# Stick-breaking attention over prompt and pages: the prompt head's value products placed ahead of the next page scores, the page scores' transposes behind the page values

**Profiler page.** One profiled execution on the slowest core, in us unless ns is written; L12 is line 12 of the kernel. 1 busy time (PEld: TensorE's weight loads), 2 busy tenths in 40 slices (PEclk: granted clock), 3 DMA queues, 4 the chain that ended last, 5 costly groups with the idle time before them and its releaser, 6 DMA issues.

```text
span 1735.3 us, 31324 instructions
## 1 busy us (share of the span) xinstructions
PE 1631.7 (94%) x12350; PEld 1459.8 (84%) x12350; DVE 881.3 (51%) x1536; ACT 591.9 (34%) x945; POOL 91.2 (5%) x168
## 2 busy tenths in 40 slices
PE   6899998999989999999999799988799999999996
PEld 6799985444479999999999789975599999999995
DVE  4544554556637544444446646755437444444445
ACT  4222223454435322332225433333236222223324
POOL 0000001324300000000000000000000000000000
PEclk9999999999989999999999898997799999999998
DMA  4312118889752222222222211232111222222221
GB/s 170 122 53 95 61 59 299 287 327 353 258 194 96 73 74 97 97 73 74 95 97 82 72 54 50 80 116 98 60 49 64 83 98 74 73 95 97 73 73 54
DMA packets 50521, 195.13 MB, mean 112 GB/s; under 512 B 7325, under 2 KB 9534, under 8 KB 36610
## 3 DMA queue, kind: packets, MB, share of 16 engines
q1 hardware_dynamic: 35938, 139.49, 22.7%
q0 software_dynamic: 14496, 54.41, 8.3%
HBM read 182.19 MB, written 11.68 MB: 112 GB/s over the span
## 4 chain that ended last, share of the span: by engine, by line
PE 82%; DVE 7%; ACT 3%; DMA 3%; issue 3%; SPq 2%; POOLq 0%; POOL 0%; DVEq 0%; ACTq 0%
PE ps L307 22%; PE ps L309 22%; PE ps L308 21%; DMA kbuf<-in_k_cache_dram 3%; SPq L1290 2%; PE ps L1311 2%; ACT whi L292 1%; DVE wlo L296 1%; PE ps L1338 1%; PE ps L2066 1%; PE ps L2051 1%; PE ps L2060 1%; PE ps L1546 1%; PE ps L2074 1%; PE ps L1504 1%
## 5 line engine op out<-in xcount | busy, mean ns | idle before, releaser
L307 PE MATMUL ps<-xhi,whi 128*128 128x280 f32 x2112 | 627.9, 297 | 29.7 <-DVE wlo L296 17.5
L309 PE MATMUL ps<-xhi,wlo 128*128 128x280 f32 x2112 | 620.6, 294 | 0.0
L308 PE MATMUL ps<-xlo,whi 128*128 128x280 f32 x2112 | 620.0, 294 | 0.0
L307 PEld LDWEIGHTS ps<-xhi,whi 128*128 128x128 f32 x2112 | 403.3, 191 | 37.1 <-DVE wlo L296 19.4
L308 PEld LDWEIGHTS ps<-xlo,whi 128*128 128x128 f32 x2112 | 402.9, 191 | 0.5
L309 PEld LDWEIGHTS ps<-xhi,wlo 128*128 128x128 f32 x2112 | 402.7, 191 | 0.0
L296 DVE TENSOR_TENSOR wlo<-raw,whi 128x2048 fp32r<-128x2048 f32 x98 | 224.5, 2291 | 211.3 <-ACT whi L292 210.7
L292 ACT ACTIVATE whi<-raw 128x2048 fp32r<-128x2048 f32 x97 | 185.4, 1912 | 403.3 <-PE ps L309 402.4
L307 PE MATMUL ps<-dhi,whi 128*128 128x280 f32 x1024 | 300.5, 293 | 5.0 <-DVE wlo L296 4.6
L309 PE MATMUL ps<-dhi,wlo 128*128 128x280 f32 x1024 | 300.2, 293 | 0.0
L308 PE MATMUL ps<-dlo,whi 128*128 128x280 f32 x1024 | 299.2, 292 | 0.0
(11 more groups left out here) (397 smaller groups left out, 1479.6 us busy)
## 6 DMA issues: line engine op xcount, KB each, us to landing
raw<-in_weights_dram SPq DMA_DIRECT2D x98, 1024.0 KB, 4.8
kbuf<-in_k_cache_dram SPq DMA_DIRECT2D x128, 256.0 KB, 5.2
vbuf<-in_v_cache_dram POOLq DMA_DIRECT2D x128, 256.0 KB, 8.3
s0b<-in_gla_in_dram POOLq DMA_DIRECT2D x4, 1024.0 KB, 5.1
out_dram<-s0b POOLq DMA_DIRECT2D x4, 1024.0 KB, 4.1
hT<-in_x_dram SPq DMA_DIRECT2D x2, 1120.0 KB, 8.3
out_dram<-pj POOLq DMA_DIRECT2D x2, 1120.0 KB, 9.4
hT<-in_x_dram POOLq DMA_DIRECT2D x2, 1120.0 KB, 14.2
```

The source lines that it names most:

```text
L307: pe.matmul(out, whi[:, par, t, :], hi, start=first, stop=False)
L308: pe.matmul(out, whi[:, par, t, :], lo, start=False, stop=False)
L309: return pe.matmul(out, wlo[:, par, t, :], hi, start=False, stop=last)
```

**Timings so far.**

| | before |
|---|---|
| median of 3 runs | 1742.26 us |
| profiled execution, its own time | 1736.93 us |
| its span | 1735.3 us |
| PE busy | 1631.7 us (94%) |
| DVE busy | 881.3 us (51%) |
| ACT busy | 591.9 us (34%) |
| in the stretch from 310 to 490 us, which holds the attention: PE busy | 173.59 of 180 us |
| the same stretch: DMA | 0.88 busy, 323 GB/s |
| the same stretch: granted TensorE clock | 0.99 of full speed |

**Task.**

```python
z = jnp.einsum('bthd,bshd->bhts', q, k) * (DH_B ** -0.5) + bias
log_stay = jnp.where(mask, jax.nn.log_sigmoid(-z), 0.0)
after = lax.cumsum(log_stay, axis=3, reverse=True)
after = jnp.concatenate([after[..., 1:], jnp.zeros_like(after[..., :1])], axis=-1)
w = jnp.where(mask, jnp.exp(jax.nn.log_sigmoid(z) + after), 0.0)
return jnp.einsum('bhts,bshd->bthd', w, v)
...
# decode: 16 pages of 128 tokens for each of the 8 sequences
k_past = cache_sb_k[e][page_table].reshape(DB, -1, H_B, DH_B)
v_past = cache_sb_v[e][page_table].reshape(DB, -1, H_B, DH_B)
```

**Patch.** In PE's step, `pv_prompt_pe` moves ahead of `qk_pe`, and `tr_pe` moves behind `pv_pe`. In ACT's step, `psoft_meta_act` moves ahead of `page_z_act`. DVE's order, the first turn and all buffers stay.

```diff
@@ attn_pe, step @@
                 if u == 2:
                     values_pe(pe, i, u)
+                pv_prompt_pe(pe, i, u)
                 if not last:
                     qk_pe(pe, i, u + 1)
-                pv_prompt_pe(pe, i, u)
+                pv_pe(pe, i, u)
                 if not last:
                     tr_pe(pe, i, u + 1)
-                pv_pe(pe, i, u)
             later_turns(pe, step)
@@ attn_act, step @@
                     psoft_act(act, i, u + 1)
+                    psoft_meta_act(act, i, u + 1)
                     page_z_act(act, i, u + 1)
-                    psoft_meta_act(act, i, u + 1)
                     page_act(act, i, u + 1)
```

**Predicted.** PE, nearly always busy, and in every second turn the page scores' wait for keys were taken as bounds. Copy waits (+3 us) and earlier value loads (0 to +1) summed to +3 to +4 us: 1745.5 us, range 1738 to 1755.

**After the run.** Change in run time: +0.89%.

The changed kernel takes 1751.36 us, the median of 22 runs (1741.74 to 1765.71), against 1738.92 us for the kernel before in 22 runs of its own (1724.38 to 1745.37). The ratio is 1.0089, with a 95% interval of 1.0066 to 1.0111: slower by 12.4 us by the medians and by some 15 us by the ratio. A ratio is taken over the fast runs of each kernel alone; of all the runs told here only two, of the nine with the page value products moved up alone, were slow ones. The profiled execution of the changed kernel took 1760.1 us, so it shows more of the loss than the median has.

The account below looks back on a forecast made before the run.

Parts of the forecast that it names:

- the direction: Whole kernel: slower by over 0.2%, chance 0.45; within 0.2% had 0.37, faster by over 0.2% had 0.18.
- the key wait isn't filled: Keys' loop: the same products stand between one page score and the next, so scores and key release only move later together.
- PE stands about 1 us for the value copies, three times: Prompt products right behind the value transposes, in three steps with new values: PE waits for DVE's copy, +3 us.
- slack for the later transposes: DVE and ACT: the later transposes act on these engines, which have slack to spare; no size given.
- The earlier release of the prompt's buffer `sp`: DVE and ACT: the earlier release acts on these engines, which have slack to spare; no size given.
- the earlier value loads: Keys' loop: value loads begin some 4 us sooner, keys land 0 to 2 us later; -3 to +8 us, middle 0 to +1.

**Why the prediction was right on the direction and the range, and where its sum was off.**

The change was forecast at 1745.5 us, 3 to 4 us slower, in a range of 1738 to 1755; it measured 1751.36 against 1738.92 us, a ratio of 1.0089. The direction came out right for the smaller part of the reason: the 3 to 4 us of the forecast were VectorE's copies of the values, and the bulk of the loss came from a term that the sum put at about nothing. That the time lay within the range is owed to its width, and in part to luck.

The main cause: with the prompt products out of the way, the page value products follow the page scores at once, so the next values are asked for 1.5 us after the page scores end, not 5.5. Keys and values then share the transfer engines from the start, a key page takes a median of 9.9 us to land and not 4.9, and the page scores wait 16.3 us for keys over the attention, where they waited 5.8. With the value loads alone held back to about their old place, the order otherwise unchanged, the ratio fell from 1.0089 (1.0066 to 1.0111) to 1.0023 (0.9996 to 1.0051); with half the bytes of each value page the waits for keys fell to 0.6 us, and the attention took 172.24 us, 15.7 less than the changed kernel's. The Trainium skill, in the page "DMA: Bandwidth & Descriptors", section "Queues, rings and completion order", says that each DMA engine goes round the queues that have work for it, a packet at a time; the trace agrees as far as it shows, with the key pages' 9.9 us beside the value pages' 9.2 where it was 4.9 beside 9.0.

Point by point:

- The step that the key wait isn't filled, and that the page scores and the release of the keys only move later together, was right. Moving the prompt products ahead of the page scores put work in front of the wait, and took the same work away behind it. The wait didn't shrink: in the changed order with the value loads held back it was 8.2 us, and 5.8 before the change.
- The step that PE stands about 1 us for the value copies, three times, was right: three waits of 1.06 us, 3.2 us in all. The prompt products used to have the page scores in front of them, and those covered VectorE's copies.
- The step that VectorE and ScalarE have slack for the later transposes was right: with the late transposes and ScalarE's order alone the kernel took 1733.67 us, ratio 0.9993 (0.9962 to 1.0024). The earlier release of the prompt's buffer `sp` was not tried by itself.
- The term of the sum that was mis-sized is the earlier value loads. They were put at -3 to +8 us, with a middle of 0 to +1, on the argument that a turn's 8.4 MB would land about 1 us sooner, and the keys 0 to 2 us later. The waits for keys grew by 10.5 us in the profiled execution (16.3 against 5.8). The gain in rate wasn't there. It was read from the 253 GB/s put down to the keys alone, over a stretch that begins 4 us before the keys are asked for; in the 12 us from the page scores' end the transfers moved 332 GB/s before and 339 after, and in one turn before they ran at 382 to 408 GB/s for 14 us on end. The bytes of a turn need some 21 us in any case (8.4 MB at 395 GB/s, an estimate). What counts is not when all bytes land but when the keys do, and they lost their head start: from the page scores' end to the last key it took 24.3 us where it had taken 22.4. In the other turns the keys had been in time before (page scores start 20.6 us after the last ones end); there they now land 3 us late or more, for in all five turns the page scores went on only 23.6 to 25.3 us after the last ones ended. That made five turns wait, not every second one. And since both loads are now through at about the same time, the transfers stand still while the page scores run (0 GB/s from 392.37 to 394.37 us), which in every second turn before they didn't.
- A term was left out: TensorE's clock. Behind some of the waits the granted clock fell from 2.4 GHz to its lower level, 1.2 GHz, and the products that follow ran slower. This took about 5 us of the 18.75 in the profiled execution: 1.7 us each in two turns, in which 25 page score products took 4.89 us and not 3.19 (granted clock 0.60 over the stretch), and 1.3 us in the last turn, whose last prompt and page products began 6.33 us apart and not 5.02 (0.53, and 0.67 before).

Together: 10.5 us (keys) + 3.2 (copies) + 4.7 (clock) is 18.4 of the 18.75 us by which the attention was longer. The profiled execution was 8.7 us above the changed kernel's median, so that the shares at the median are smaller, in proportions that no run here tells. With the value loads held back the ratio of 1.0023 that is left fits the wait for the copies, but its interval reaches below 1, and its one profiled execution had some 7 us of lower clock besides. Between that kernel and the changed one lie 0.0066, some 11 us (an estimate from the two ratios): more than the +8 us at which the term of the value loads ended.

**What to carry to other kernels.**

Where transfers of two kinds together fill the transfer engines (here 382 to 408 GB/s) and only one of them is waited for, the start of the other is part of the schedule: a reorder that frees its buffer sooner takes bandwidth from the one that is on the chain. Before moving work in an engine's program order, look at which buffers come free sooner, which queue that starts, and what it will share the engines with. And moving work from behind a wait to ahead of it fills nothing when the wait's own release hangs on what follows it; go once round the loop first. Here two load loops that were brought into step also ended in step, and then nothing moved while the buffers were being read.

**What the runs showed that was not expected.**

A wait on PE of only 1.06 us, for the copies of the values, was in some steps followed by a stretch at the lower of the clock's two levels, and in others not. In the run with the value loads held back, the same eight prompt products took 4.09, 4.12 and 2.42 us behind the same wait; with half of each value page they took 4.12, 4.12 and 4.11 us. The granted clock over the first and the third of the run with the loads held back:

```profile
356.40:360.40 4.00, 4.00 (x9) 2.20 (x8) 0.00 (x0) 3.94 (x4) 0.00 (x0) 0.58 1.04 390
```
```profile
469.60:472.00 2.40, 2.40 (x10) 1.44 (x9) 0.00 (x0) 2.34 (x3) 0.00 (x0) 1.00 1.03 388
```

In the changed kernel's profile three such waits stood and none of the three sets of prompt products slowed down; it was the page scores behind two of the key waits that did:

```profile
389.00:392.60 3.60, 0.54 (x6) 0.00 (x0) 1.06 (x1) 3.54 (x4) 0.00 (x0) 1.00 0.69 254
392.70:395.50 2.80, 2.80 (x28) 0.91 (x32) 2.25 (x8) 0.75 (x2) 0.00 (x0) 1.00 0.00 0
...
443.00:448.00 5.00, 1.77 (x11) 0.69 (x9) 1.22 (x1) 4.87 (x6) 0.00 (x0) 1.00 0.80 296
448.40:452.70 4.30, 4.28 (x24) 1.14 (x28) 3.08 (x11) 0.32 (x1) 0.00 (x0) 0.60 0.00 0
```

Behind the key wait that ended at 392.68 the clock stayed at full speed, behind the one that ended at 448.42 it was 0.60 over the stretch. So here a wait on PE cost in some cases 1.7 us more than its length (in one, page scores of 5.51 us in place of 3.19 with the loads held back, 2.3 us), and whether it did changed from one wait to the next. This may be part of why single runs of the changed kernel lie 24 us apart; that was not tried.
